# Stick-breaking attention woven between expert gathers: from turns of two heads to a pipeline of single heads

**Profile.** How to read it: one execution, slowest core, us unless ns; L and a number is a source line. 1 busy time by engine, 2 the same in 40 slices (tenths; PEclk the granted TensorE clock), 3 DMA queues, 4 the chain that set the end, 5 groups by cost and what they waited for, 6 DMA issues and landing times.

```text
span 3466.2 us, 27674 instructions
## 1 busy us (share of the span) xinstructions
PE 2397.2 (69%) x9136; PEld 1002.9 (29%) x9136; DVE 2049.6 (59%) x4406; ACT 695.0 (20%) x1920; POOL 2285.5 (66%) x2135
## 2 busy tenths in 40 slices
PE   7589647656666679767874678877774557665676
PEld 4556433211111124433430135554340111110111
DVE  8834988864444463455796463454698454445441
ACT  4441001100001121362110121464110111111111
POOL 6210077787777776677777776575677777777763
PEclk9799868877777789878987789988897878888888
DMA  3051189999999999999998999997998999999995
GB/s 112 1 201 55 61 318 397 407 337 409 409 409 409 409 400 405 402 388 393 406 403 325 409 403 404 378 340 273 406 405 325 409 398 401 407 409 409 409 384 194
DMA packets 359631, 1197.60 MB, mean 346 GB/s; under 512 B 34880, under 2 KB 44608, under 8 KB 359488
## 3 DMA queue, kind: packets, MB, share of 16 engines
q0 software_dynamic: 294912, 1073.87, 79.4%
q1 hardware_dynamic: 64000, 119.86, 9.3%
q10 hardware_dynamic: 576, 2.10, 0.2%
HBM read 1193.59 MB, written 2.10 MB: 345 GB/s over the span
## 4 chain that ended last, share of the span: by engine, by line
POOL 32%; PE 24%; DMA 19%; issue 12%; DVE 10%; ACT 2%; SPq 0%; POOLq 0%; DVEq 0%; ACTq 0%
POOL arena L1561 31%; DMA arena<-in_peer_v,arena 15%; PE ps L438 11%; PE ps L669 7%; DVE arena L1407 3%; DMA arena<-in_peer_u,arena 3%; PE ps L590 2%; DVE arena L983 2%; PE ps L344 2%; PE ps L697 1%; DVE arena L1303 1%; DMA wring<-in_w_kv 1%; POOL arena L1509 1%; DVE arena L1241 0%; DVE arena L1253 0%
## 5 line engine op out<-in xcount | busy, mean ns | idle before, releaser
L1407 DVE CUSTOM_DVE_ANT_0 arena<-arena,h 128x1024 f32<-128x1024 f32 x1024 | 1237.8, 1224 | 1018.0 <-DMA arena<-in_peer_u,arena 1001.4
L669 PE MATMUL ps<-arena 128*32 128x512 f32 x4096 | 1295.1, 786 | 754.5 <-DMA arena<-in_peer_v,arena 653.2
L1561 POOL DMA_INDIRECT arena<-in_peer_u,arena x1024 | 1109.1, 1083 | 586.5 <-issue 305.5
L1561 POOL DMA_INDIRECT arena<-in_peer_v,arena x1024 | 1083.1, 1058 | 452.7 <-issue 271.7
L669 PEld LDWEIGHTS ps<-arena 128*32 128x32 f32 x4096 | 218.3, 125 | 1713.3 <-DMA arena<-in_peer_v,arena 1065.1
L937 ACT ACTIVATE arena<-hot,arena 128x32 f32<-128x32 f32 x1024 | 243.2, 309 | 771.8 <-PE ps L669 770.6
L438 PE MATMUL ps<-arena,wring 128*128 128x256 f32 x1536 | 355.4, 390 | 8.3 <-issue 6.8
L438 PEld LDWEIGHTS ps<-arena,wring 128*128 128x128 f32 x1536 | 294.8, 195 | 92.8 <-issue 51.5
L438 PE MATMUL ps<-wring,arena 128*128 128x512 f32 x576 | 259.4, 607 | 12.9 <-ACT arena L767 6.6
L807 ACT COPY arena<-ps 128x256 f32<-128x256 f32 (+1 forms) x136 | 60.2, 460 | 602.9 <-PE ps L438 544.8
L438 PEld LDWEIGHTS ps<-wring,arena 128*128 128x128 f32 x576 | 109.6, 194 | 163.9 <-issue 153.6
(11 more groups left out here) (170 smaller groups left out, 1900.7 us busy)
## 6 DMA issues: line engine op xcount, KB each, us to landing
wring<-in_peer_w_q SPq DMA_DIRECT2D x16, 2048.0 KB, 19.0
arena<-in_peer_u,arena POOLq DMA_INDIRECT x1024, 10.5
arena<-in_peer_v,arena POOLq DMA_INDIRECT x1024, 10.4
wring<-in_ple_gate SPq DMA_DIRECT2D x8, 2048.0 KB, 19.7
wring<-in_w_kv SPq DMA_DIRECT2D x8, 2048.0 KB, 19.0
arena<-in_w_glu SPq DMA_DIRECT2D x4, 2048.0 KB, 17.8
wring<-in_w_q SPq DMA_DIRECT2D x4, 2048.0 KB, 19.8
wring<-in_w_o SPq DMA_DIRECT2D x4, 2048.0 KB, 19.7
```

The source lines that it names most:

```text
L669: i = pe.matmul(ps[CHUNK * r:CHUNK * r + CHUNK, 6 + n0, :], spot[q], v_ring[q][:, n0 * HALF:(n0 + 1) * HALF], start=(g == 0), stop=(g == G ...
L1407: dve.tensor_tensor_reduce(u_ring[q], u_ring[q], hb(b % TB), 1.0, 0.0, ALU.mult, ALU.add, actv[k % 2][:, n % CHUNK:n % CHUNK + 1]).then_in ...
L1561: pool.indirect_dma_start(ring[n % RING], None, table, bass.IndirectOffsetOnAxis(index[:, c:c + 1], 0)).then_inc(landed[n % RING], 16)
```

**Starting point.**

| what | value |
|---|---|
| time, median of 3 runs | 3465.88 us (3465.74 to 3471.21) |
| profiled execution: its time, its span | 3467.92 us, 3466.2 us |
| busy PE, DVE, ACT, POOL | 69%, 59%, 20%, 66% |
| gathers | 294912 packets, 1073.87 MB, 79.4% of the DMA engines' span |
| 900 to 1100 us (gathers without attention) | 409 GB/s |
| 1440 to 1580 us (attention, hf = 0) | 395 GB/s |
| 2200 to 2400 us (attention, hf = 1) | 317 GB/s |

**Computes.**

```python
z = jnp.einsum('bqhd,bkhd->bhqk', qb, kb).astype(jnp.float32) * scale
mask = jnp.arange(t1)[None, :] < jnp.arange(t0, t1)[:, None]
log_keep = jnp.where(mask, jax.nn.log_sigmoid(-z), 0.0)
later = lax.cumsum(log_keep, axis=3, reverse=True) - log_keep
w = jnp.where(mask, jnp.exp(jax.nn.log_sigmoid(z) + later), 0.0)
outs.append(jnp.einsum('bhqk,bkhd->bqhd', w.astype(vb.dtype), vb))
```

**Modification.** The attention runs in 18 turns of one head. In turn hd, TensorE does the sums of head hd - 1, the values of head hd - 2 and then the scores of head hd; ScalarE does the last Exp of head hd - 1, the copy of head hd - 2 and `soft` of head hd; VectorE does its part of head hd. Turns take two steps and one step by turns, so that the attention has 27 steps and not 25. Buffers, helper functions and waits of the single operations are those of before.

```diff
-        ATTENTION = 3 * HEADS // 2 + 1
+        ATTENTION = 3 * (HEADS + 2) // 2
...
-                for hd in range(0, HEADS, 2):
-                    for e in range(2):
-                        if hd > 0:
-                            values(hf, hd - 2 + e)
-                    for e in range(2):
-                        scores(hf, hd + e)
-                    yield
-                    yield
-                    for e in range(2):
-                        log_weights(hf, hd + e)
-                    yield
-                for e in range(2):
-                    values(hf, HEADS - 2 + e)
-                yield
+                for hd in range(HEADS + 2):
+                    if 1 <= hd <= HEADS:
+                        log_weights(hf, hd - 1)
+                    if hd >= 2:
+                        values(hf, hd - 2)
+                    if hd < HEADS:
+                        scores(hf, hd)
+                    for _ in range(2 - hd % 2):
+                        yield
...
             def attention(hf):
-                for hd in range(0, HEADS, 2):
-                    for e in range(2):
-                        if hd > 0:
-                            outputs(hf, hd - 2 + e)
-                    for e in range(2):
-                        soft(hf, hd + e)
-                    yield
-                    yield
-                    for e in range(2):
-                        act.wait_ge(s["sum_full"], hf * HEADS + hd + e + 1)
-                        act.activation(ez[e][:, 0:ZW[hf]], strips(hf, hd + e), ACT.Exp).then_inc(s["weights_set"], 1)
-                    yield
-                for e in range(2):
-                    outputs(hf, HEADS - 2 + e)
-                yield
+                for hd in range(HEADS + 2):
+                    if 1 <= hd <= HEADS:
+                        act.wait_ge(s["sum_full"], hf * HEADS + hd)
+                        act.activation(ez[(hd - 1) % 2][:, 0:ZW[hf]], strips(hf, hd - 1), ACT.Exp).then_inc(s["weights_set"], 1)
+                    if hd >= 2:
+                        outputs(hf, hd - 2)
+                    if hd < HEADS:
+                        soft(hf, hd)
+                    for _ in range(2 - hd % 2):
+                        yield
...
             def attention(hf):
-                for hd in range(0, HEADS, 2):
-                    yield
-                    for e in range(2):
-                        x, w = sp_[e], ZW[hf]
...
-                    yield
-                    yield
-                yield
+                for hd in range(HEADS + 2):
+                    if hd < HEADS:
+                        x, w = sp_[hd % 2], ZW[hf]
...
+                    for _ in range(2 - hd % 2):
+                        yield
```

More of the change, by code:

```diff
@@ L1354, in attention @@
             def attention(hf):
-                for hd in range(0, HEADS, 2):
-                    yield
-                    for e in range(2):
-                        x, w = sp_[e], ZW[hf]
-                        zf = ps[:, 2 * e:2 * e + 2, :].rearrange("p b n -> p (b n)")[:, 0:w]
-                        dve.wait_ge(s["z_exp"], 3 * (hf * HEADS + hd + e) + 3)
-                        stt(x[:, 0:w], zf, 0.0, ez[e][:, 0:w], ALU.max, ALU.add)
+                for hd in range(HEADS + 2):
+                    if hd < HEADS:
+                        x, w = sp_[hd % 2], ZW[hf]
+                        zf = ps[:, 2 * (hd % 2):2 * (hd % 2) + 2, :].rearrange("p b n -> p (b n)")[:, 0:w]
+                        dve.wait_ge(s["z_exp"], 3 * (hf * HEADS + hd) + 3)
+                        stt(x[:, 0:w], zf, 0.0, ez[hd % 2][:, 0:w], ALU.max, ALU.add)
                         step.settle()
```

**Forecast.** The second-half attention's head-to-head chain was taken as the bound: sixteen turns of 13.9 us, 222 against 184, 38 more, less 9 for groups and about 3 for the first half, giving 3492 us, range 3468 to 3524.

**Effect.** Slower: a run takes 1.5% more time than it did.

The changed kernel takes 3517.52 us (median of 7 runs, 3505.98 to 3522.81), the kernel before in the same comparison 3465.81 us (median of 8): a ratio of 1.0146, 95% interval 1.0129 to 1.0163, or 51.7 us more. The profiled execution has a span of 3511.5 us, 45.3 us more than before.

What follows compares the result with a forecast made beforehand.

Steps and rivals of the forecast that it cites:

- That the attention of the second half sets the time, and the gathers elsewhere: Whole kernel: gathers set the pace at 409 GB/s without attention; in second-half attention, at 317, the head-to-head chain does.
- The first half of the queries: Attention of the first half: about 3 us less, as strips are shorter and the rate is nearly full.
- That the loop of a turn becomes serial: Second-half attention: the next sums wait for this head's way through ScalarE and VectorE, uncovered by another head on TensorE.
- The loop at 13.9 us a turn: Second-half attention after the change: one head's turn takes 13.9 us, from a range of 13.0 to 15.8.
- the sums of one head: TensorE's sums in each turn: 4.10 to 6.87 us, the times of a pair's second and first head before.
- the rest of the turn: Each turn without its sums: 3.07 us for values and scores plus 5.86 from first Abs to first sums, 8.93 us.
- A pair of heads at 23.01 us before the change: Second-half attention of the kernel before: two heads take 23.01 us, 11.5 a head; eight pairs 184 us.
- the forecast of 26 us more: Whole kernel: 38 us more from the turns, 9 given back, about 3 less for the first half; slower 0.72.
- That the stage gives time back, since it holds 27 of 87 steps: Second-half attention: 16.1 groups of gathers and not 15.3, which gives back 9 us at 409 GB/s.
- The other side, that the waits before the sums vanish, at 3425 us: Second-half attention: engines slip past one another, the 3.07 us wait and most rate loss (45 us) vanish; faster 0.15.

**Why the prediction was right, and where its sum fell short.**

The main cause: in the changed order TensorE does the sums of head h - 1 ahead of the scores of head h, and the next sums need this very head's way through ScalarE and VectorE. All of it stands in one line: sums, values, scores, Abs, Exp, table, Ln, VectorE, sums. In the attention of the second half of the queries a turn of one head took 15.8 us on average, where a pair of heads had taken 25.0, or 12.5 a head; that stage grew from 209.8 to 259.2 us, and the kernel from 3465.8 to 3517.5 us. Moving only the scores ahead of the sums on TensorE gave 3469.9 us; turning ScalarE's order round as well, so that the last Exp comes after the next head's Abs, Exp and Ln, gave 3442.5 us. Same turns of one head, same steps, same operations: the order was the cost.

- *That the attention of the second half sets the time, and the gathers elsewhere*: right for the changed kernel. The gathers ran at 257 GB/s in this stage, against 409 where there is no attention, and from the first sums to the last the chain of work holds no gather. In the kernel before it holds only in part: there the chain went through gathers ahead of three of the eight pairs. The first half of the queries cost nothing (the forecast had 3 us less): both kernels reached the second within 0.6 us of each other.
- *That the loop of a turn becomes serial*: right; the chain of work goes through every piece of it, each waiting for the one before.
- *The loop at 13.9 us a turn*: too short. From the sums of the second head to those of the last, fourteen turns, it is 220.89 / 14 = 15.8 us (the chain of work: start us, us, what):

```profile
2216.47 5.20 PE ps L590 x18
...
2437.36 6.12 PE ps L590 x18
```

The term that was mis-sized is the sums of one head. The forecast had 4.10 us at best and 6.87 at worst, what the second and the first head of a pair had taken, and by its 13.9 it took about 5 (the rest of the turn was put at 8.93), on the ground that the granted clock was 0.85 over the stage; over these fifteen the chain has 4.6 to 7.2, 6.2 in the mean. 1.2 us in each of 16 turns is 20 us. The rest came to 9.5 and not 8.93 us, another 10 us in all, partly because values and scores take 1.66 and 1.73 us one after the other and not 3.07, and partly from one turn of 19.5 us with ScalarE's gelu.
- *A pair of heads at 23.01 us before the change*: too short as well, which hid half of that error. The forecast took one pair for all eight. From the first pair's sums to the eighth's in the kernel before it is 175.21 / 7 = 25.0 us, with 19.1 to 30.0 for single pairs:

```profile
2212.12 3.46 PE ps L590 x18
...
2387.33 5.03 PE ps L590 x18
```

Sixteen turns at 15.8 are 252 us and not the 222 forecast, eight pairs at 25.0 are 200 and not 184: 52 us more and not 38. That the forecast of 26 us more came no further from the measured 51.7 is in part luck, since the two errors cancel in part.
- *Why the sums are slow*: TensorE waited 67.5 us for VectorE ahead of the sums in this stage, 15 times, 4.5 us on average; in the turn looked at the granted clock fell from 1.00 to 0.50 in that wait, and the sums began at 0.50, as they did in 13 of the 15 turns from 2216.47 us on (mean over their first 2.4 us); with the wait filled the granted clock was 1.00 over the whole stage. What else the clock goes by is not shown. Before, the first head of a pair paid that, in seven of eight pairs (5.3 to 7.0 us on the chain, and 4.1 once; in the pair of the earlier trace rows the clock was 0.50 over the first 3.4 us of its sums); the second followed without a wait, with 3.9 to 4.0. With 20 matmuls that nothing reads put into the wait, the clock stayed at 1.00, the sums took 4.13 us and the kernel 3481.7 us, 36 us less than without them. So more than half of the loss goes when the clock is kept up, and 17 us stay. It is no clean split: in most turns the added matmuls themselves are on the chain (14.0 us a turn, 13.4 where they are not), and no run kept the clock up in the kernel before, which lost time to it as well.
- *That the stage gives time back, since it holds 27 of 87 steps*: right in the number of groups, 124 gathers and not 118 in the stage, but the time given back was smaller. The forecast had 9 us, and 3 for the first half; in the profiled executions all but this stage is 4.1 us shorter. Pairs with two empty steps more took 3457.4 us, 6.9 us below the kernel before, but with 120 gathers in a stage that itself became 14 us shorter, so this is another effect, and its cause is open. It also says that the dealing of the steps alone can move the stage by 14 us. Against these pairs, with the same 27 steps, the changed kernel is some 59 us slower.
- *The other side, that the waits before the sums vanish, at 3425 us*: it didn't come about. The idle time of TensorE just before the first matmuls of the sums was 53.5 us in 200 us of the stage, against 37.7 before:

```profile
L590 PE MATMUL ps<-arena,ntri 128*128 128x256 f32 x96 | 35.0, 452 | 37.7 <-DVE arena L1366 37.7
```

It was 28.5 us with only the scores moved ahead, 2.5 with the wait filled, and zero with both orders turned round.

**What to carry to other kernels.**

A software pipeline of stages on several engines gained nothing here from more stages (3517.5 us against 3465.8), since the engine in the middle was told to do the late stage of the last item, which still waits, ahead of the first stage of the next. Write down, for each turn, what the first instruction of every engine waits for, and add up the loop: here a turn was 15.8 us on average with the sums first, 12.8 with the scores first, and 11.0 with ScalarE's order turned round too, 9.9 at its shortest. Price an operation that follows a wait on TensorE at the clock that the wait leaves behind, not at the one of the same operation in a busy stretch: here it was 0.50 in 13 of 15 turns, after waits of 4.0 to 5.9 us, and the sums took 6.2 us on average, against 4.13 at 1.00. And take the length of a turn from all turns of the stage: one pair of 23.0 us stood here for eight of 19.1 to 30.0.

**What the runs showed of the hardware that was not expected.**

- Work that nobody needs made the kernel faster: 20 matmuls of 128 columns a turn, 4.66 us, took 36 us off the time, since the sums behind them took 4.1 us and not 6.2. With both orders turned round some turns still ran values and scores so slowly, 3.25 and 3.28 us and not 1.66 and 1.72; in the turn from 2280.94 us the granted clock was 0.50 over both, after a wait of TensorE of 3.64 us.
- A table load of ScalarE between Exp and Ln takes 1.28 us in each of the 16 turns of this stage, and next to nothing beside it: in the turn looked at Exp ends at 2308.28, the load runs from 2308.30, Ln starts at 2309.59.
